# Token lists of a mixture-of-experts layer built by one-hot products on TensorE instead of scatters through DRAM, with four smaller reorderings

## The diff under test

Five things change:

- The scatters to the DRAM table, its initial fill and its read-back go. VectorE builds, for each of the 20 (16) groups of 128 pairs, a 128x128 one-hot matrix A of the row in the tile and a 128 x 2 x 50 (47) matrix B that holds destination and gate at the pair's tile; 20 (16) f32 matmuls that accumulate in one PSUM bank make the lists, and VectorE reads indices and gates from there. Of the six gather buffers, GpSimd clears three, VectorE three.
- In layer 0's projection, the norm activations of the next tile are issued in two halves, with the eviction of the transposes between them.
- The casts into the bf16 copy: 9 experts instead of 8 in layer 0; 18 pieces of 1 MB during the conv instead of 21 (and 3 right behind it), the other 9 during the projection beside those of w_q; the four loads of w_out are issued over ten steps of the conv instead of in one.
- The further tiles stand among all experts from the fifth on, instead of one behind each of the experts 13 to 30 (layer 0) or 16 to 30 (layer 1).
- GpSimd issues the scatter of tile i before the weight load of tile i+5, instead of after it. In layer 0, two further prefetches come after the first gathers and one before the last row of the norm.

```diff
-                ("tabs", [128, nti, 4], F32), ...
+                ("gate", [128, nti], F32), ...
+                ("oh", [128, 2 * nt, nti], F32), ("A", [128, 2 * nt, 128], F32), ("B", [128, 2 * nt, 2, nti], F32),
...
         for e in range(NEXP):
             order.append(('e', e))
-            if NEXP - 1 - NOV[l] <= e < NEXP - 1:
-                order.append(('x', e - (NEXP - 1 - NOV[l])))
+            while e >= 4 and len(order) - e - 1 < (e - 3) * NOV[l] // 27:
+                order.append(('x', len(order) - e - 1))
...
+        def slots(l):
+            n = 2 * NT[l]
+            pe.wait_ge(v_rt.sem, v_rt.at[l, 'ab'])
+            for k in range(n):
+                m = pe.matmul(PS[4][:, 0:2 * NTL[l]], lhsT=R[l]["A"][:, k, :], rhs=R[l]["B"][:, k].rearrange("p c t -> p (c t)"), start=(k == 0), stop=(k == n - 1))
+            m.then_inc(p_rt.sem, 1)
...
                 if l == 0 and i + 1 < len(tiles):
-                    norm_out(i + 1)
+                    norm_out(i + 1, (0,))
                 if i > 0:
                     turn_out(i - 1)
                     logits_out(i - 1)
+                if l == 0 and i + 1 < len(tiles):
+                    norm_out(i + 1, (1,))
...
+            dve.tensor_tensor(out=r["oh"][:], in0=f2("xt")..., in1=cfv('iota')[:, 0:nti]..., op=ALU.is_equal).then_inc(vc.sem, 1)
...
+            dve.tensor_tensor(out=r["A"][:], in0=f2("pos")..., in1=cfv('iota')..., op=ALU.is_equal)
+            dve.wait_ge(vc.sem, vc.up())
+            dve.tensor_tensor(out=r["B"][:, :, 0, :], in0=r["oh"][:], in1=cfv(f'dst{l}')..., op=ALU.mult)
+            dve.tensor_tensor(out=r["B"][:, :, 1, :], in0=r["oh"][:], in1=f2("gk")..., op=ALU.mult).then_inc(v_rt.sem, 1)
...
-            dve.wait_ge(d_tabs, 16 * (l + 1))
-            dve.tensor_copy(out=r["itok"][:], in_=r["tabs"][:, :, 0])
-            dve.tensor_copy(out=r["idst"][:], in_=r["tabs"][:, :, 1]).then_inc(v_rt.sem, 1)
+            dve.wait_ge(p_rt.sem, p_rt.at[l, 'tab'])
+            dve.tensor_scalar(out=r["fd"][:], in0=PS[4][:, 0:nti], scalar1=OOB, scalar2=None, op0=ALU.add).then_inc(vc.sem, 1)
+            dve.tensor_copy(out=r["gate"][:], in_=PS[4][:, nti:2 * nti])
...
+            dve.tensor_copy(out=r["itok"][:], in_=r["fd"][:]).then_inc(v_rt.sem, 1)
...
-            for t in range(NT[l]):
-                for k in range(2):
-                    pool.indirect_dma_start(out=tbl[l][:, :], out_offset=bass.IndirectOffsetOnAxis(ap=r["row"][:, k, t:t + 1], axis=0), in_=r["rec"][:, t, k, :],
-                                            in_offset=None, bounds_check=limits[128 * NTL[l] - 1], oob_is_err=False).then_inc(d_sc, 16)
...
             for i in range(NE[l]):
                 t, g = TILE_OF[l][i], g_y[l, i]
                 gather(i + AHEAD)
-                load_expert(l, i + NSLOT)
                 pool.wait_ge(a_y.sem, a_y.at[l, i, 2])
                 pool.wait_ge(v_ye.sem, v_ye.at[l, i, 3])
                 pool.indirect_dma_start(out=ysc[l][:, :], ...).then_inc(r_y.sem(g), 16)
+                load_expert(l, i + NSLOT)
...
             if j >= 2:
                 keep(0, *todo.pop(0))
-                if j % 2 == 1:
+                if j % 3 == 2 and j > 2:
                     keep(0, *todo.pop(0))
...
-                for q in range(4):
+            for q in range(4):
+                if j == 3 + 3 * q:
                     pool.dma_start(out=wpr[0][:, q * 4:(q + 1) * 4, :]..., in_=wout_d[:, q * 4 * D:(q + 1) * 4 * D]).then_inc(d_wpr[0], 16)
-        while todo:
-            keep(0, *todo.pop(0))
         for i in range(NT[0]):
+            if todo:
+                keep(0, *todo.pop(0))
             keep_q(i)
```

More of the change, by code:

```diff
@@ L40 @@
 AHEAD = 5
-CVT = ([5 + (27 * i + 13) // 8 for i in range(8)], [5 + (27 * i + 13) // 8 for i in range(8)])
+CVT = ([5 + (27 * i + 13) // 9 for i in range(9)], [5 + (27 * i + 13) // 8 for i in range(8)])
 NY = 4
+CONV_CASTS = 18
 XTILES = [(0, 128), (128, 176)] + [(176 + 128 * k, 304 + 128 * k) for k in range(8)]
@@ L253, in build @@
     REND = []
+    o2 = BSQ0 - NY * 8192 - 8192 - 2048 - 1024
     for l in range(2):
@@ L368, in build @@
     d_wpr = [sem("d_wout"), sem("d_wo")]
-    d_wd, d_wrt, d_gam, d_tinit, d_tabs, d_sc, d_wkv, d_ya, d_yb = [sem(n) for n in ("d_wd", "d_wrt", "d_gam", "d_tinit", "d_tabs", "d_sc", "d_wkv", "d_ya", "d_yb")]
+    d_wd, d_wrt, d_gam, d_wkv, d_ya, d_yb = [sem(n) for n in ("d_wd", "d_wrt", "d_gam", "d_wkv", "d_ya", "d_yb")]
     r_xs = Ring(nc, "d_xs", 3)
@@ L394, in build @@
             weights_in[l, i] = (h, got[h])
[L397 to L402, removed]
-    for i in range(10):
[L404 to L409, removed]
+    THIRDS = [[('e', l, k, c) for k in range(len(CVT[l])) for c in range(3)] for l in range(2)]
+    casts = THIRDS[0][:CONV_CASTS]
+    for i in range(10):
+        casts += THIRDS[0][CONV_CASTS + i:CONV_CASTS + i + 1] + [('q', i)]
+    casts += THIRDS[1]
+    cast_no = {k: n for n, k in enumerate(casts)}
     JG = [(j, g) for j in range(NJ) for g in range(4)]
@@ L447, in build @@
     hr_no = {k: i for i, k in enumerate([(0, i) for i in range(10)] + [('q', i) for i in range(2, 10)] + [(1, i) for i in range(8)])}
-    v_rt = Tick(nc, "v_rt", [(l, s) for l in range(2) for s in ('gd', 'Mb', 'dm', 'rec', 'widx', 'xg', 'idx')])
+    v_rt = Tick(nc, "v_rt", [(l, s) for l in range(2) for s in ('gd', 'Mb', 'dm', 'ab', 'widx', 'idx', 'xg')])
     a_rt = Tick(nc, "a_rt", [(l, s) for l in range(2) for s in ('gexp', 'sg')])
-    p_rt = Tick(nc, "p_rt", [(l, s) for l in range(2) for s in ('rank', 'cnt')])
-    g_tinit = Tick(nc, "g_tinit", range(2))
+    g_xg = Tick(nc, "g_xg", range(2))
+    p_rt = Tick(nc, "p_rt", [(l, s) for l in range(2) for s in ('rank', 'cnt', 'tab')])
     LE = [(l, i) for l in range(2) for i in range(NE[l])]
@@ L697, in tensor_program @@
         ranks(0)
+        slots(0)
         experts(0)
@@ L837, in tensor_program @@
         ranks(1)
+        slots(1)
         experts(1)
@@ L881, in scalar_program, with norm_out @@
         m.then_inc(a_bc.sem, 1)
-        def norm_out(i):
+        def norm_out(i, halves):
             c0, n = TILES0[i]
-            for h in range(2):
+            for h in halves:
                 act.wait_ge(v_nrm.sem, v_nrm.at[i, h])
@@ L916, in projection @@
             if l == 0:
-                norm_out(0)
+                norm_out(0, (0, 1))
             for i, (c0, n) in enumerate(tiles):
@@ L959, in experts @@
                     act.wait_ge(p_y.sem, p_y.at[l, i, q])
-                    act.activation(out=YS[l][g % NY][:, q * 512:(q + 1) * 512], in_=PS[4 + q], func=AF.Copy, scale=R[l]["tabs"][:, t, 2:3]).then_inc(a_y.sem, 1)
+                    act.activation(out=YS[l][g % NY][:, q * 512:(q + 1) * 512], in_=PS[4 + q], func=AF.Copy, scale=R[l]["gate"][:, t:t + 1]).then_inc(a_y.sem, 1)
         projection(0)
@@ L1228, in route @@
             dve.wait_ge(a_rt.sem, a_rt.at[l, 'sg'])
-            dve.tensor_tensor(out=rec[:, :, 0, 2], in0=r["gw"][:], in1=r["gsg"][:], op=ALU.mult).then_inc(vc.sem, 1)
+            dve.tensor_tensor(out=gk[:, 0], in0=r["gw"][:], in1=r["gsg"][:], op=ALU.mult).then_inc(vc.sem, 1)
             dve.wait_ge(vc.sem, vc.up())
-            dve.tensor_tensor(out=rec[:, :, 1, 2], in0=r["gw"][:], in1=rec[:, :, 0, 2], op=ALU.subtract)
+            dve.tensor_tensor(out=gk[:, 1], in0=r["gw"][:], in1=gk[:, 0], op=ALU.subtract)
             dve.wait_ge(p_rt.sem, p_rt.at[l, 'cnt'])
@@ L1241, in route @@
             dve.wait_ge(vc.sem, vc.up())
+            for i in (8,) if l == 0 else (5, 6, 7):
+                dve.wait_ge(*r_hr.of(hr_no[l, i]))
             cur = r["ov"]
@@ L1289, in route @@
                 dve.wait_ge(vc.sem, vc.up())
-            dve.tensor_copy(out=r["row"][:], in_=r["pos"][:]).then_inc(v_rt.sem, 1)
+            n2 = 2 * nt
+            dve.tensor_tensor(out=r["oh"][:], in0=f2("xt").unsqueeze(2).broadcast_to([128, n2, nti]),
+                              in1=cfv('iota')[:, 0:nti].unsqueeze(1).broadcast_to([128, n2, nti]), op=ALU.is_equal).then_inc(vc.sem, 1)
             for i in range(2):
                 dve.wait_ge(*r_hw.of(row_no[l, NT[l] - 1 - i]))
+            dve.tensor_tensor(out=r["A"][:], in0=f2("pos").unsqueeze(2).broadcast_to([128, n2, 128]),
+                              in1=cfv('iota').unsqueeze(1).broadcast_to([128, n2, 128]), op=ALU.is_equal)
+            dve.wait_ge(vc.sem, vc.up())
+            dve.tensor_tensor(out=r["B"][:, :, 0, :], in0=r["oh"][:], in1=cfv(f'dst{l}').unsqueeze(2).broadcast_to([128, n2, nti]), op=ALU.mult)
+            dve.tensor_tensor(out=r["B"][:, :, 1, :], in0=r["oh"][:], in1=f2("gk").unsqueeze(2).broadcast_to([128, n2, nti]), op=ALU.mult).then_inc(v_rt.sem, 1)
             ca, cl = r["ca"], r["cl"]
@@ L1317, in route @@
             dve.tensor_copy(out=r["widx"][:, 2, :], in_=wrow[:]).then_inc(v_rt.sem, 1)
[L1319 to L1322, removed]
+            dve.wait_ge(p_rt.sem, p_rt.at[l, 'tab'])
```

(46 more changed lines are left out.)

43 lines of the change are left out of this document (11 added, 32 removed).

## What the kernel has to compute

```python
for layer in range(2):
    if layer == 0:
        mix = conformer_conv(h, ...)          # D -> 2D, GLU, causal conv of 31, LayerNorm, SiLU, D -> D
    else:
        q = rope_partial(h @ w_q + b_q)
        mix = swa_with_sinks(q, k_sh, v_sh, sinks) @ w_o + b_o
    h = layer_norm(ALPHA * h + mix)           # ln_mix
    ffn = hier_moe(h, ...)
    h = layer_norm(ALPHA * h + ffn)           # ln_ffn
    if layer == 0:
        k_sh = rope_partial(h @ w_k + b_k); v_sh = h @ w_v + b_v
return h[:, 16:]

def hier_moe(h, wg, bg, we, be, w1, w3, w2):
    g_w, g_idx = top_k(softmax(xt @ wg + bg), 1)
    e_w, e_idx = top_k(softmax(expert logits of group g_idx), 2);  e_w /= sum(e_w)
    gate = one_hot(8 * g_idx + e_idx) * g_w * e_w
    hid = silu(xt @ w1[e]) * (xt @ w3[e]) * gate
    return sum over e of hid @ w2[e]
```

## Where the time went without the edit

| what | value |
|---|---|
| median of 3 runs | 2873.38 us (2861.96 to 2901.93) |
| the profiled execution, its time | 2884.65 us |
| its span, slowest of 8 cores (2830.0 to 2883.6) | 2883.6 us |
| PE / DVE / ACT / POOL busy | 63% / 38% / 32% / 16% |
| DMA moved by this core, mean | 500.46 MB, 174 GB/s |
| routing of layer 0, from the last logits to the indices | 769.0 to 847.3 us |
| expert tiles, layer 0 (50 tiles) | 858.8 to 1449 us |
| expert tiles, layer 1 (47 tiles) | 2187.1 to 2762 us |
| one period of the projection in layer 0, five in a row | 27.3 to 27.6 us |
| ten of a half tile's 8 to 16 norm activations on ScalarE, in the chain there | 3.94 us |
| one VectorE pass over 640 f32 elements per partition, in the routing (`trk`) | 0.83 us |

### Its profile

The page is one execution under the profiler, slowest core; times in us unless marked ns, Lnnn a source line. Parts: engine busy times, 40 slices in busy tenths (PEclk is TensorE's granted clock), DMA queues, the critical chain, the costliest instruction groups (busy, mean ns, idle before and its releaser), DMA issues.

```text
span 2883.6 us, 40533 instructions; the slowest of 8 cores (2830.0 to 2883.6 us)
## 1 busy us (share of the span) xinstructions
PE 1820.7 (63%) x15753; PEld 1216.5 (42%) x15753; DVE 1091.4 (38%) x1584; ACT 908.5 (32%) x1288; POOL 465.5 (16%) x573
## 2 busy tenths in 40 slices
PE   1959996888515343767644887779925335676720
PEld 1747773344314243555531333335524334455520
DVE  0636563645512111222226554545451111222258
ACT  1648886445102111222212334532112111222210
POOL 1000000000132121344300000000023112333300
PEclk9979997888758676899876997569967677888865
DMA  8599989942589998878984776969778998978877
GB/s 118 84 151 130 132 122 144 150 135 95 115 149 228 218 197 197 194 170 191 206 270 175 197 197 113 133 130 166 201 134 168 215 208 202 217 171 192 185 276 262
DMA packets 105148, 500.46 MB, mean 174 GB/s; under 512 B 45225, under 2 KB 45865, under 8 KB 54162
## 3 DMA queue, kind: packets, MB, share of 16 engines
q0 software_dynamic: 81136, 311.50, 62.5%
q1 hardware_dynamic: 23826, 186.37, 18.7%
HBM read 903.09 MB, written 206.55 MB: 385 GB/s over the span
## 4 chain that ended last, share of the span: by engine, by line
PE 42%; another core or an unknown queue 16%; DMA 15%; DVE 9%; issue 7%; ACT 7%; POOL 1%; DVEq 0%; SPq 0%; ACTq 0%; POOLq 0%
PE ps L682 8%; PE ps L693 6%; PE ps L722 5%; PE ps L631 5%; PE ps L551 5%; PE ps L553 4%; DMA wex<-w 4%; PE ps L532 2%; DMA xs<-xe 2%; DMA ysc<-y,g_idst 2%; ACT z L889 2%; DMA tbl<-g_rec,g_row 2%; DVE lnst L1130 2%; DMA hrow<-hbt 1%
## 5 line engine op out<-in xcount | busy, mean ns | idle before, releaser
L682 PE MATMUL ps<-xT,wex 128*128 128x128 bf16 x6208 | 411.7, 233 | 276.0 <-DMA wex<-w 255.9
L682 PEld LDWEIGHTS ps<-xT,wex 128*128 128x128 bf16 x6208 | 403.2, 106 | 312.5 <-issue 302.7
L693 PE MATMUL ps<-wex,hid 128*128 128x512 bf16 x776 | 228.2, 447 | 179.7 <-DVE hid L1340 173.9
L1348 DVE TENSOR_SCALAR y<-ps,g_tabs 128x512 f32<-128x512 f32 x194 | 143.2, 749 | 456.3 <-DMA ysc<-y,g_idst 359.3
L960 ACT ACTIVATE y<-ps,g_tabs 128x512 f32<-128x512 f32 x194 | 129.6, 687 | 433.9 <-DMA ysc<-y,g_idst 359.2
L852 ACT ACTIVATE z<-ps,cf_sb 32x300 bf16<-32x300 f32 x256 | 236.2, 923 | 32.0 <-PE ps L532 29.5
L1340 DVE TENSOR_TENSOR hid<-ps,sa 128x256 bf16<-128x256 f32 x97 | 41.2, 424 | 486.7 <-ACT sa L953 448.7
L667 PE MATMUL ps<-cb_sb,xg 128*128 128x128 bf16 x1552 | 113.5, 222 | 163.2 <-DMA xg<-hrow,g_itok 144.9
L693 PEld LDWEIGHTS ps<-wex,hid 128*128 128x128 bf16 x776 | 78.0, 109 | 289.7 <-issue 240.7
L1093 DVE SCALAR_TENSOR_TENSOR Y<-ps,cf_sb,fs 32x300 bf16<-32x300 f32 x256 | 134.8, 526 | 154.8 <-ACT fs L866 151.5
L953 ACT ACTIVATE sa<-ps 128x256 f32<-128x256 f32 x97 | 37.3, 384 | 464.8 <-PE ps L682 240.9
(11 more groups left out here) (209 smaller groups left out, 2575.6 us busy)
## 6 DMA issues: line engine op xcount, KB each, us to landing
wex<-w POOLq DMA_DIRECT2D x144, 1024.0 KB
wbf<-w POOLq DMA_DIRECT2D x48, 1024.0 KB, 20.4
wex<-wbf SPq DMA_DIRECT2D x16, 3072.0 KB
hres<-rt SPq DMA_DIRECT2D x17, 1024.0 KB, 6.8
wsl<-win POOLq DMA_DIRECT2D x16, 1024.0 KB, 13.8
rt<-xe SPq DMA_DIRECT2D x9, 1024.0 KB, 7.5
cq_h<-hres SPq DMA_DIRECT2D x9, 1024.0 KB, 10.6
cq_ya<-ysc SPq DMA_DIRECT2D x9, 1024.0 KB, 6.9
```

The lines of the kernel that those rows point to most:

```text
L682: m = pe.matmul(PH_[:, c:c + 128], lhsT=w13[:, kc, c:c + 128], rhs=xt[:, kc, :], start=(kc == 0), stop=(kc == NJ - 1))
L693: m = pe.matmul(PS[4 + q][:, :], lhsT=hd[:, f, :], rhs=w2[:, f, q * 512:(q + 1) * 512], start=(f == 0), stop=(f == 1))
L1348: dve.tensor_scalar(out=YS[l][g % NY][:, q * 512:(q + 1) * 512], in0=PS[4 + q], scalar1=R[l]["tabs"][:, t, 2:3], scalar2=None, op0=ALU.mul ...
```

## Measured

Faster: a run takes 3.4% less time than it did.

The changed kernel takes 2782.6 us (median of 4 runs, 2765.35 to 2787.96) against 2887.65 us for the kernel before (4 runs, 2861.96 to 2908.01): ratio 0.9664, 95% interval 0.9619 to 0.9709, about 105 us or 3.4% faster. The profiled execution spans 2781.4 us. The kernel before stood at 2873.38 us in its first three runs; the fourth moved its median up by 14 us. Times are medians of all runs of a kernel, while ratios and intervals leave out the slow run that some kernels had among their four, so the two can differ by a few us.

What follows compares the result with a forecast made beforehand. The prediction took the lists' way through DRAM to bound the routing, and weights, then TensorE and steps between engines, the expert tiles. Terms of 60, 45, 25 and 15 us sum to 145, giving 2728 us, between 2660 and 2800.

Steps and rivals of the forecast that it cites:

- four terms of the sum: Whole kernel: 60 us for layer 0's routing and experts, 45 for layer 1's, 25 for the conv, 15 for the norm.
- Routing, said to shrink by 45 and 31 us: Token lists without the way through DRAM: chain 45 us shorter in layer 0 and 31 in layer 1, not all kept.
- priced 13: Routing: the one-hot way costs 13 us, about 4 for A, 3 for B, some 5 for index work, little on TensorE.
- Layer 0, routing and experts, said to give 60 us: Layer 0's routing and expert tiles together: 60 us off, as further tiles fill waits for weights after an earlier start.
- The 39 us that I took for the rate of the second part: Expert tiles behind the 13th expert: at 214 GB/s instead of 191, their 359 us would shrink to 320.
- Layer 1, said to give 45 us: Layer 1's routing and expert tiles together: 45 us off, counted beside layer 0's 60 us.
- The conv, said to give 25 us: Conv: spreading the burst of w_out loads and casts removes about 25 us of the single 30.7 us weight wait.
- The split norm, said to give 15 us: Layer 0's projection: at most 3.94 us out of each of nine periods, part given back later, 15 us in all.
- The strongest way to no gain over 2%: Expert stages paced by weights end to end; only conv, norm and a few us of routing stay: 2825 us; within 2%: 0.07.

## Afterwards

### Why the prediction was right in direction and too high by 40 us

I predicted 145 us off (2873 to 2728 us); 105 came (2887.65 to 2782.6, ratio 0.9664, interval 0.9619 to 0.9709). The time lies inside the range of 2660 to 2800 us. Of the four terms of the sum, two came out and two were far too large: layer 1 and the split norm hold the 40 us that are missing. One of the two that came out did so in part by luck.

**The main cause.** The kernel got faster because, from the projection's end to the last expert tile, the DMA engines that bring the expert weights are left idle less. In the median core the two stretches fell from 706.6 to 647.9 and from 656.2 to 640.5 us, 74 us together, and the time in them in which these engines are idle fell by 63 us, from 56 to 16 and from 67 to 44. On core 0 their busy share rose from 0.90 to 0.97 and from 0.88 to 0.93, with work that did not fall: 657 us before and 663 after in layer 0, 582 and 594 in layer 1. In the median core the work did fall in layer 0, from 650 to 632 us, and grew in layer 1 from 589 to 596. The other 26 us came from the conv. That bytes and not TensorE set the pace is shown by leaving out a third of the weights, from the sixth tile of each layer on: 263 us less with every matmul kept. Of the parts of the change, the lists by one-hot products alone gave 40 us (ratio 0.9862, 0.9782 to 0.9943); lists and conv together 0.9751; all of it 0.9664.

**Routing, said to shrink by 45 and 31 us: right.** 42 and 30 us. The way through DRAM (57.6 us from the row numbers to the indices) became 15 us, where I had priced 13.

The Trainium skill, "DMA: Bandwidth & Descriptors", section "Issuing engines are not separate DMA queues", says that DMAs of all issuing engines run on the same 16 DMA engines and interleave. The trace of before agrees: GpSimd's 20 scatters to the table, 16 bytes a record, took 37.5 us from issue to landing in the median beside its weight loads, and the last landed some 8 us after the rate had fallen from 164 to 25 GB/s at the end of those loads. SyncE's write of 100 KB to the table, issued during the loads, took 19.4 us; its read of 100 KB behind them took 2.1.

**Layer 0, routing and experts, said to give 60 us: the size was right, in part by luck.** 59 us in the median core. The argument was that an earlier start is given back in part and the spread of the further tiles wins some back. An earlier start was given back in part (with the lists alone the stretch fell by 37 us, the routing in it by 41), but the spread had no share of its own: with the old tile order the kernel ran at 0.9648, with the weight load ahead of the scatter again at 0.9662, and with both undone and the norm whole at 0.9751. Either order alone keeps core 0's DMA share in layer 0 at 0.96 or 0.97, and with neither it is 0.92. I had counted on the tile order to turn waits into time and had left the scatter order out; they are two ways to one end. The 39 us that I took for the rate of the second part also rest on a part cut short: on core 0 the last expert matmul of layer 0 starts at 1478 us and not at 1449, and over 1090 to 1478 us the rate was 198 GB/s, from which 214 would give 29 us. And I put nothing on the ninth expert kept in bf16. With eight of them again, and the old casts and w_out loads in the conv, the expert tiles of layer 0 took 592.8 us instead of 578.2, and the DMA engines' work in that stretch 646 us instead of 632: some 14 of the 59 us.

**Layer 1, said to give 45 us: the step that failed.** 16 us. Step: "I count 60 us for layer 0's routing and experts together and 45 for layer 1's". I carried layer 0's argument over and did not see that the change moves a weight load behind the first gathers in both layers, and not in layer 0 alone, as my list of what changes has it: layer 1 now issues two during its routing instead of three. The DMA engines then stood empty for 11.6 us of a 58 us routing, and the expert tiles took 580.8 us instead of 564.9. With that one load put back ahead of the gathers they took 554.5 us, routing and experts of layer 1 together 622.8 us instead of 640.5, and the whole kernel 2753.41 us (ratio 0.9596, 0.9533 to 0.9658). So a reordering that came with the lists took some 18 us. Even without it layer 1 gains 33 us and not 45, little more than the 30 us of its routing; the other 12 us that I counted on are not there, and no run shows why.

**The conv, said to give 25 us: right.** 26 us. The single wait of 30.7 us for a weight slice became three of 7.6 us together; with the burst of w_out loads and the old casts put back it was 36.5 us, and the projection started 29 us later. Which of the two causes it was not separated.

**The split norm, said to give 15 us: wrong, it gave 1.** The periods of 27.3 to 27.8 us in layer 0's projection became periods of 27.1 to 27.5 us, most of them 27.2. The chain of work that ended last in the changed kernel shows the end of one:

```profile
562.35 3.63 PE ps L594 x32
...
566.27 0.17 ACT z L892
566.45 0.23 issue
566.67 2.80 ACT z L892 x7
569.47 0.25 issue
569.72 0.37 PE ps L623
570.09 5.25 PE ps L625 x16
```

TensorE's waits in this stage, before and after, say what was traded:

```profile
PE ps L591 <- ACT hTf L907: 32.3, 10, 6.9
```
```profile
PE ps L623 <- ACT z L892: 39.5, 9, 9.7
PE ps L585 <- ACT hTf L910: 7.6, 10, 3.8
```

The transposes' eviction comes earlier (TensorE waits 7.6 us for it, 32.3 before), but the second half of the activations now stands behind the logits' matmuls and their copy, and TensorE cannot start the next tile without it: it waits 39.5 us there, 9.7 of it for the first tile as before. Together that is 47.1 us against 42.0, so the step that failed is the part that the split gives back: I had named it and priced it too low, and it takes all of the gain. The stage is 1 us shorter all the same, as TensorE was busy in it for 218.9 us instead of 225.2, at a granted clock of 0.92 instead of 0.88; no run shows why the clock was higher.

**The strongest way to no gain over 2%,** that the weights pace both stages end to end, was half right: they do, yet on core 0 the DMA engines were busy only 0.90 and 0.88 of the time, and an earlier list and better issue order fill the rest. At a share of 1, layer 0's 657 us of DMA work would be the floor; the change took 46 of the 73 us above it on core 0.

### What to carry to other kernels

Where weights stream through a stage, work out the DMA engines' busy time (stretch x share), on a typical core as well as the slowest, before pricing anything else: a change that leaves it alone can gain only what lies between it and the stretch, and two changes that fill the same gap don't add up. When a serial step is shortened, look at what was being loaded during it, and at which loads the new order lets go out before it. A long wait of ScalarE or VectorE is worth nothing until the wait that stands behind it on the bounding engine is shorter.

### What was not expected of the hardware

- In the expert stages, where about half of the bytes are loads in 1 MB pieces that cast f32 in DRAM to bf16 in SBUF, on all eight cores at once, core 0 moved 194 to 212 GB/s with its 16 DMA engines 0.88 to 0.98 busy. In the conv stage, with casts from DRAM to DRAM among the loads, the engines were 1.0 busy at 139 GB/s. The same share is not the same rate.
- One expert's 3 MB of bf16 weights read from the bf16 copy instead of cast from f32 took 22 us off the DMA engines' time in the queue of the casting loads and put 8 us on the queue of the plain loads (medians over the cores, 9 such experts against 8). In the changed kernel nine of the 27 casts that fill the copy run during layer 0's projection, where core 0's DMA share rose from 0.56 to 0.82 and the stage did not get longer (257 and 256 us).
- Twenty f32 matmuls with 100 columns show as 40 matmuls (median 421 ns) and took 7.39 us, 370 ns for each of the twenty, half of the new way to the indices. TensorE had waited before them (33.8 us in two waits, one in each layer), and the granted clock of the 8 us was 0.63. The Trainium skill, "FP8 and Floating Point Precision", section "TensorE Precision Notes", counts four passes through the array for a true f32 product; the trace has two matmul records and two weight loads (median 333 ns each) for one, so how they stand to four passes isn't seen here.
- With a third of the expert weights left out, the kernel before ran at 2648 to 2673 us on four cores and 2538 to 2557 us on the other four, with granted clocks of 0.83 to 0.84 on all. The changed kernel with the same weights left out did so much less (2492 to 2523 and 2470 to 2493 us). Why was not looked into.
